# Second expert rows: from a diagonal matmul and VectorE's adds to rows scaled in place on ScalarE and added by transposes on TensorE

## The chip, the cores and the metric

One Trainium2 chip, one of its cores. The metric is the device time of the whole program in microseconds (us). Three runs of the kernel before took 3595.38, 3599.61 and 3599.94 us, median 3599.61.

## What is computed

One decoder layer over 1024 prompt rows and 64 sample rows of 1024 numbers: a norm and projections, a pooling mixer, attention with forget gates (prompt, and sample rows against a paged cache), a gated merge, and an expert layer in which each row picks single neurons. The change lies in the expert layer:

```python
idx = ...                                     # 8 heads x 16 picks of 16384 experts for each row
g = jax.nn.softmax(top_s, axis=-1)
u = peer_u[idx]                               # first rows, 1024 numbers each
a = jax.nn.gelu(einsum('cd,chkd->chk', xc, u), approximate=False)
v = peer_v[idx]                               # second rows, 1024 numbers each
y = einsum('chk,chkd->cd', g * a, v)          # weighted sum of the second rows
```

All of it is in f32. The result is `h + y`, where `h` is the stream ahead of the expert layer.

## The kernel before

The 1088 rows are nine tiles: eight of 128 prompt rows and one (number 4, `S`) of the 64 sample rows, which stands as 128 half rows of picks. The tiles run in three groups, [0, 1], [2, 3, 4] and [5, 6, 7, 8]. Within a group come projections, attention, gates and merge, the output projection and the queries of the expert layer.

A pick is one column of `idx`: for each of a tile's 128 rows one expert. For a pick, POOL starts an indirect DMA that gathers 128 first rows (512 KB) into `ubuf`, a ring of 8 (line 980). VectorE multiplies them with the tile's rows and sums (`dot`, L2408). Eight dots make a group: ScalarE takes Gelu (L1994), VectorE multiplies by the softmax weights in `gw` (L2415). Then 128 second rows are gathered into `vbuf`, a second ring of 8 (L992), and added with their weights.

Work is laid out by slots. Slot n holds the gather and the dot of pick n (0 to 1087), the second rows that `VAT[n]` names (at least 10 slots after their dots), and a piece of whatever else is going on: the next group's stages, the choice of experts for the next tile, or the dense pass. The list is the same for all engines; each runs its own part in program order. POOL, SP, ScalarE and VectorE do the picks of a slot and then its stages; TensorE does the stages first. The table `TAKEN` says how many second rows each stretch of 32 slots takes.

Seven tiles (0, 1, 2, 4, 6, 7, 8) gather second rows, 832 picks in all. Tiles 3 and 5 get theirs in a dense pass (slots 712 to 1086): VectorE builds one-hot matrices (`oh`, L2466 and L2469), ScalarE scales them (`ow`, L1965), TensorE multiplies them (`wm`, L1681), ScalarE copies the result out (`we`, L1977), and TensorE multiplies it with the whole table, which SP loads block by block (`dm`, L1697).

A second row of a gathered tile goes one of two ways, chosen by the planner. On TensorE: ScalarE writes the diagonal matrix of the 128 weights into `dg`, a ring of four (L2004, a slot ahead of its use), and TensorE multiplies it with the 128 x 1024 rows as two matmuls of 512 columns into `pY`, two banks of PSUM, in rows-by-features order (L1724). A 512-column f32 matmul stands as two records in the trace, so a pick has four. On VectorE: one scalar_tensor_tensor adds weight times rows to `acc` (L2429); `acc` starts as `h`. The planner's rule is

```python
OWN = [0, 0, 3, 9, 14, 4, 22, 6, 4, 15, 21, 7, 21, 20, 18, 13, 13, 15, 8, ...]
on_dve = k < 4 or (k > 4 and owed >= 0.5)
```

where k is the pick's number within its tile and `OWN` says how many VectorE takes in each 32 slots. That puts 344 picks on VectorE and 488 on TensorE. At the end of a tile, two slots after its last pick, VectorE adds `pY` to `acc` (`rows_done`, L2441) and SP stores it. A tile's first pick on TensorE waits until the tile before it has been read out of `pY`; the first four picks of a tile are VectorE's for that reason. For the sample tile TensorE first folds its halves together (`fold`, L1705).

## Time and profile before

| | |
|---|---|
| median of three runs | 3599.61 us |
| profiled execution, first to last instruction (its span) | 3496.3 us |
| median less span | 103.3 us |
| TensorE busy | 3015.2 us, 86% |
| VectorE busy | 2640.8 us, 76% |
| ScalarE busy | 833.1 us, 24% |
| POOL busy | 2267.8 us, 65% |
| bytes by DMA | 1261.58 MB, mean 361 GB/s |
| chain of waits that ended last | TensorE 37%, DMA 23%, POOL 17%, VectorE 12%, issue 8% |

The profile gives one execution's span; what lies around it is known only as the difference to the runs' median. Shares of the whole span mix stages that wait for different things, so the rows further down are cut into stages. The stages in us from the span's start: 0 to 290, group 0 alone, without gathers; 290 to 594, first picks and group 1's projections; 594 to 687, its attention; 687 to 835, the sample attention; 835 to 941, gates of group 1; 941 to 1035, its output projection and queries; 1035 to 1474, tile 1's end, group 2's projections and scores; 1474 to 1670, its attention; 1670 to 1845, its gates; 1845 to 2023, output projection and queries; 2023 to 2304, the choice of experts alone; 2304 to the end, the dense pass beside the gathers, whose one-hot part stands at 2304 to 2551 and 2885 to 3149. In `OWN` the stage of 835 to 941 is where VectorE takes all picks, and so are most of 687 to 835 and 1770 to 1925.

### The profile page before, as it was taken

Reading aid. Unit: us, or ns where it says so; the run is one execution under the profiler, and the core shown is the slowest. Engines: PE = TensorE matmul, PEld = TensorE weight load, DVE = VectorE, ACT = ScalarE, POOL = GpSimd, SP = SyncE. Lnnn points to the kernel's source line nnn. Section 1 sums busy time; section 2 is a strip of 40 time slices with the busy share of each in tenths; the row PEclk is TensorE's granted clock in tenths of the full one; section 3 lists DMA queues with packets and bytes.
Section 4 is the critical chain, followed back from the end, with each engine's and each line's share of the span. In section 5 each row is a group of like instructions: output and inputs, shape, how many; then the busy total and the mean of one; then the engine's idle time right before and its main releaser. Section 6 shows DMA issues by size and latency. Waiting matters only on the chain.

```text
span 3496.3 us, 32133 instructions
## 1 busy us (share of the span) xinstructions
PE 3015.2 (86%) x8978; PEld 1535.9 (44%) x8978; DVE 2640.8 (76%) x6158; ACT 833.1 (24%) x2063; POOL 2267.8 (65%) x1942
## 2 busy tenths in 40 slices
PE   7897798899988898888997996559998899989987
PEld 4665344567554443433443431125543344544332
DVE  2217878797778888878998899889966778875566
ACT  2111232422122332143221121125510014530000
POOL 0005644688556657788886677777776666777775
PEclk9898798878998998989998998779999999989998
DMA  6349987999999999999999999999999999999998
GB/s 158 102 146 368 386 287 242 327 399 383 400 336 381 361 400 356 370 370 353 387 384 395 407 384 374 356 382 409 408 409 409 409 408 409 408 396 409 409 409 346
DMA packets 426294, 1261.58 MB, mean 361 GB/s; under 512 B 61063, under 2 KB 106791, under 8 KB 426106
## 3 DMA queue, kind: packets, MB, share of 16 engines
q0 software_dynamic: 276480, 1006.76, 74.2%
q1 hardware_dynamic: 141701, 247.01, 20.5%
q10 hardware_dynamic: 7936, 5.77, 0.5%
q8 instruction: 73, 1.20, 0.1%
q14 instruction: 104, 0.85, 0.1%
HBM read 1230.09 MB, written 29.29 MB: 360 GB/s over the span
## 4 chain that ended last, share of the span: by engine, by line
PE 37%; DMA 23%; POOL 17%; DVE 12%; issue 8%; SPq 2%; ACT 1%; ACTq 0%; POOLq 0%; DVEq 0%
PE pY L1724 9%; POOL ubuf L980 9%; DMA vbuf<-in_peer_v_dram,idx 9%; POOL vbuf L992 7%; DMA ubuf<-in_peer_u_dram,idx 7%; PE pb L1346 5%; PE pb L1592 4%; DVE ubuf L2408 4%; PE pb L1610 4%; PE pb L1697 3%; PE pb L1638 2%; DMA R<-in_w_in_dram 2%; PE pb L1681 2%; DMA R<-c_scratch 2%; DVE acc L2429 1%
## 5 line engine op out<-in xcount | busy, mean ns | idle before, releaser
L980 POOL DMA_INDIRECT ubuf<-in_peer_u_dram,idx x1088 | 1296.8, 1192 | 842.7 <-DVE idx L2392 293.2
L2408 DVE CUSTOM_DVE_ANT_0 ubuf<-ubuf,hnf 128x1024 f32<-128x1024 f32 x946 | 1141.8, 1221 | 278.7 <-DMA ubuf<-in_peer_u_dram,idx 271.2
L992 POOL DMA_INDIRECT vbuf<-in_peer_v_dram,idx x832 | 967.9, 1163 | 371.5 <-issue 219.5
L1724 PE MATMUL pY<-vbuf,dg 128*128 128x512 f32 (+1 forms) x1952 | 1012.2, 650 | 217.5 <-DMA vbuf<-in_peer_v_dram,idx 174.1
L1724 PEld LDWEIGHTS pY<-vbuf,dg 128*128 128x128 f32 (+1 forms) x1952 | 358.2, 197 | 680.7 <-issue 407.5
L2429 DVE SCALAR_TENSOR_TENSOR acc<-vbuf,gw,acc 128x1024 f32<-128x1024 f32 x344 | 441.8, 1284 | 78.7 <-DMA vbuf<-in_peer_v_dram,idx 72.7
L1697 PE MATMUL pb<-R 128*128 128x512 f32 x1024 | 457.8, 596 | 0.4 <-DMA R<-in_peer_v_dram 0.4
L1592 PE MATMUL pb<-R 128*128 128x256 f32 (+2 forms) x1152 | 360.1, 473 | 9.0 <-DMA R<-in_w_in_dram 6.3
L1697 PEld LDWEIGHTS pb<-R 128*128 128x128 f32 x1024 | 197.3, 193 | 250.0 <-issue 248.8
L1592 PEld LDWEIGHTS pb<-R 128*128 128x128 f32 x1152 | 221.2, 193 | 145.6 <-issue 92.8
L1638 PE MATMUL pb<-R 128*128 128x256 f32 (+2 forms) x768 | 250.5, 482 | 9.2 <-DMA R<-in_w_query_dram 8.4
L1994 ACT ACTIVATE eq<-eq 128x8 f32<-128x8 f32 x136 | 28.3, 208 | 921.2 <-DVE eq L2408 920.4
L2004 ACT ACTIVATE dg<-ident,gw 128x128 f32<-128x128 f32 (+1 forms) x488 | 176.6, 385 | 255.2 <-DVE gw L2415 170.7
L1346 PE MATMUL pb<-R 128*128 128x512 f32 (+1 forms) x432 | 196.3, 602 | 7.8 <-DMA R<-in_w_in_dram 6.6
L2408 DVE CUSTOM_DVE_ANT_0 ubuf<-ubuf,pb 128x1024 f32<-128x1024 f32 x142 | 172.1, 1216 | 35.8 <-DMA ubuf<-in_peer_u_dram,idx 34.1
L1638 PEld LDWEIGHTS pb<-R 128*128 128x128 f32 x768 | 149.5, 197 | 100.6 <-issue 66.9
L1681 PEld LDWEIGHTS pb<-R 128*128 128x128 f32 x1024 | 135.9, 200 | 103.6 <-ACT R L1965 77.3
L1681 PE MATMUL pb<-R 128*128 128x64 f32 x1024 | 141.6, 284 | 32.3 <-ACT R L1965 32.2
L1965 ACT ACTIVATE R<-R 128x64 f32<-128x64 f32 x512 | 135.4, 336 | 80.9 <-DVE R L2469 80.3
L1610 PE MATMUL pb<-R 128*128 128x512 f32 (+1 forms) x288 | 129.2, 610 | 9.2 <-DVE R L2292 8.8
L1346 PEld LDWEIGHTS pb<-R 128*128 128x128 f32 (+1 forms) x432 | 78.5, 187 | 105.8 <-issue 102.9
L1994 ACT ACT_TABLE_LOAD x77 | 98.8, 1283 | 1.6 <-issue 0.2
(260 smaller groups left out, 2653.0 us busy)
## 6 DMA issues: line engine op xcount, KB each, us to landing
R<-in_peer_v_dram SPq DMA_DIRECT2D x128, 512.0 KB, 6.8
R<-in_w_in_dram SPq DMA_DIRECT2D x12, 2048.0 KB, 20.2
R<-in_w_in_dram SPq DMA_DIRECT2D x24, 1024.0 KB, 12.2
R<-in_w_query_dram SPq DMA_DIRECT2D x24, 1024.0 KB, 17.0
ubuf<-in_peer_u_dram,idx POOLq DMA_INDIRECT x1088, 10.3
vbuf<-in_peer_v_dram,idx POOLq DMA_INDIRECT x832, 11.4
...
```

Of the source, the lines that this page charges most:

```text
L980: pool.indirect_dma_start(out=ubuf[:, n % RING, :], out_offset=None, in_=peer_u[0], in_offset=bass.IndirectOffsetOnAxis(ap=idx[:, t % NI, ...
L992: pool.indirect_dma_start(out=vbuf[:, v % RING, :], out_offset=None, in_=peer_v[0], in_offset=bass.IndirectOffsetOnAxis(ap=idx[:, t % NI, ...
L1346: ins = pe.matmul(pb[0:rows, 2 + o % 3, :], xnT(g)[:, c, cols(i)], wr[j % 2][:, c, :], start=(c == 0), stop=(c == KD - 1))
L1592: ins = pe.matmul(pb[:, out % 5, 0:N], w_four(x)[:, d % NG, kk * P:(kk + 1) * P], rhs, start=(d == 0), stop=(d == last))
L1610: ins = pe.matmul(pb[0:rows, b0 + half, :], mixedT(g)[:, c, cols(i)], w_rows(12 + c // 2)[:, c % 2, half * 512:(half + 1) * 512], start=(c ...
L1638: ins = pe.matmul(pb[:, 2 * (e % 2) + c, 0:N_[g]], w_cols(x)[:, d, c * P:(c + 1) * P], hnT(g)[:, d, :], start=(d == 0), stop=(d == KD - 1))
L1681: ins = pe.matmul(pb[:, 4, c:c + NB], oh_a[o % OHR][:, a, :], oh_b[o % OHR][:, a, :], start=True, stop=True)
L1697: ins = pe.matmul(pb[:, 2 * j + c, :], dw[j][:, b % NB, :], vr[u % VRR][:, c * 512:(c + 1) * 512], start=(b % NB == 0), stop=(b % NB == NB ...
L1724: ins = pe.matmul(pY[0:rows, half, :], dg[:, CPE[m] % RDG, 0:rows], vbuf[:, v % RING, half * 512:(half + 1) * 512], start=first, stop=(t ! ...
L2004: act.activation(dg[:, CPE[m] % RDG, 0:rows], eye[:, 0:rows], ACT.Copy, scale=gw[:, t % NI, k:k + 1]).then_inc(dg_d, 1)
L2408: dve.tensor_tensor_reduce(ubuf[:, n % RING, :], ubuf[:, n % RING, :], hn, 1.0, 0.0, ALU.mult, ALU.add, dots[:, q % 2, n % GRP:n % GRP + 1 ...
L2429: dve.scalar_tensor_tensor(a, vbuf[:, v % RING, :], gw[:, t % NI, k:k + 1], a, ALU.mult, ALU.add).then_inc(v_dve, 1)
```

## The change

ScalarE no longer builds a diagonal. It multiplies the 128 x 1024 rows by their weights in place in `vbuf`, in the slot of their use, after waiting for their gather. TensorE then takes each 128 x 128 block of the scaled rows as the stationary operand, transposes it against the identity, and accumulates the eight transposes of a pick in `pY`, now in features-by-rows order. At a tile's end ScalarE copies each half of `pY` into `y_half`, TensorE transposes the half back into `pY` (four transposes), and only then VectorE adds it to `acc`; `rows_done` and the store move one slot later. `OWN` is all zeros and the first five picks of a tile are VectorE's, so VectorE has 35 picks and TensorE 797. Three semaphores go and three come; `c_one` is counted on `c_hr` instead. `TAKEN` and the gathers' order are the same.

```diff
-    RING, LAG, GRP, RDG = 8, 10, 8, 4
+    RING, LAG, GRP = 8, 10, 8
...
-    OWN = [0, 0, 3, 9, 14, 4, 22, 6, 4, 15, 21, 7, 21, 20, 18, ...]
+    OWN = [0] * 35
...
-            on_dve = k < 4 or (k > 4 and owed >= 0.5)
+            on_dve = k < 5 or (k > 5 and owed >= 0.5)
...
-        dg = sb("dg", [P, RDG, P])
+        y_half = sb("y_half", [P, 4, P])
...
+        pYt = pY[:].rearrange("p a (c t) -> p (a c) t", t=P)
...
# TensorE
+                def turn_back(t, half):
+                    pe.wait_ge(yc_d, 2 * AO[t] + half + 1)
+                    for c in range(4):
+                        to = slice(c * P, (c + 1) * P)
...
+                            ins = pe.matmul(pY[:, half, to], y_half[:, c, :], ident[:], start=(c == 0), stop=(c == 3),
+                                            is_transpose=True, skip_group_check=True)
+                    if t != S or half == 0:
+                        ins.then_inc(yt_d, 1)
...
                 def picks(n):
-                    if n == VEND[S] + 1:
+                    for t in GATHERED:
+                        for half in range(2):
+                            if n == VEND[t] + 1 + half:
+                                turn_back(t, half)
+                    if n == VEND[S] + 2:
                         fold()
...
                 def weigh(m):
...
-                    pe.wait_ge(v_in[v % RING], 16 * (v // RING + 1))
-                    pe.wait_ge(dg_d, CPE[m] + 1)
-                    for half in range(2):
-                        ins = pe.matmul(pY[0:rows, half, :], dg[:, CPE[m] % RDG, 0:rows],
-                                        vbuf[:, v % RING, half * 512:(half + 1) * 512],
-                                        start=first, stop=(t != S and CPE[m] + 1 == CPE[ENDS[t]]))
+                    pe.wait_ge(vs_d, CPE[m] + 1)
+                    for c in range(KD):
+                        ins = pe.matmul(pYt[:, c, :], vbuf[:, v % RING, c * P:(c + 1) * P], ident[:],
+                                        start=(first and c % 4 == 0), stop=(last and c % 4 == 3), is_transpose=True, skip_group_check=True)
                     ins.then_inc(v_pe, 1)
...
# ScalarE
-                    for m in VAT.get(n + 1, ()):
+                    for t in GATHERED:
+                        for half in range(2):
+                            if n == VEND[t] + 1 + half:
+                                act.wait_ge(v_pe, CPE[ENDS[t]])
+                                if AO[t] or half:
+                                    act.wait_ge(yt_d, 2 * AO[t] + half)
+                                act.activation(y_half[:].rearrange("p c t -> p (c t)"), pY[:, half, :], ACT.Copy
+                                               ).then_inc(yc_d, 1)
+                    for m in VAT.get(n, ()):
                         if ON_PE[m]:
...
                             act.wait_ge(w_d, m // GRP + 1)
-                            if CPE[m] >= RDG:
-                                act.wait_ge(v_pe, CPE[m] - RDG + 1)
-                            act.activation(dg[:, CPE[m] % RDG, 0:rows], eye[:, 0:rows], ACT.Copy,
-                                           scale=gw[:, t % NI, k:k + 1]).then_inc(dg_d, 1)
+                            act.wait_ge(v_in[v % RING], 16 * (v // RING + 1))
+                            act.activation(row, row, ACT.Copy, scale=gw[:, t % NI, k:k + 1]).then_inc(vs_d, 1)
...
# VectorE
-                        if t in AO and n == VEND[t] + 2:
+                        if t in AO and n == VEND[t] + 3:
                             rows_done(t)
```

Line numbers after the change are larger by one to 24: the gates' matmuls go from L1592 to L1593, the output projection's from L1610 to L1611; the picks on TensorE go from L1724 to L1744 and on ScalarE from L2004 to L2029, the turn back is L1713, its copies L2021.

Where it moves instructions, first on TensorE at the gates of group 1, which in the kernel before hold no pick of TensorE's:

```order
L1567 MATMUL pb<-R 128x16
L1592 MATMUL pb<-R 128x320 x192
L1610 MATMUL pb<-R 128x512 x32
L1623 MATMUL pb<-ident,R 128x128 x8
L1724 MATMUL pY<-vbuf,dg 128x512 x2
```

and the same place after the change, where L1744 are the transposes of a pick:

```order
L1568 MATMUL pb<-R 128x16
L1593 MATMUL pb<-R 128x320 x18
L1744 MATMUL pY<-ident,vbuf 128x128 x8
L1593 MATMUL pb<-R 128x320 x18
L1744 MATMUL pY<-ident,vbuf 128x128 x8
L1593 MATMUL pb<-R 128x320 x12
L1744 MATMUL pY<-ident,vbuf 128x128 x8
L1593 MATMUL pb<-R 128x320 x6
L1744 MATMUL pY<-ident,vbuf 128x128 x8
```

The 192 matmuls of the gates stood without a break; now a pick's eight transposes stand after every 6 to 18 of them. On ScalarE at the same gates, L1895 is the gates' sigmoid and L1994 the Gelu of a group of picks; before:

```order
L1895 ACT_TABLE_LOAD
L1895 ACTIVATE R<-pb 128x320 x4
L1994 ACT_TABLE_LOAD
L1994 ACTIVATE eq<-eq 128x8
L1895 ACT_TABLE_LOAD
L1895 ACTIVATE R<-pb 128x320 x3
```

and after, where L1914 is the sigmoid, L2013 the Gelu and L2029 the scaling of a pick's rows:

```order
L1914 ACT_TABLE_LOAD
L1914 ACTIVATE R<-pb 128x320
L2029 ACTIVATE vbuf<-vbuf,gw 128x1024
L1914 ACTIVATE R<-pb 128x320
L2029 ACTIVATE vbuf<-vbuf,gw 128x1024 x3
L1914 ACTIVATE R<-pb 128x320
L2029 ACTIVATE vbuf<-vbuf,gw 128x1024
L1914 ACTIVATE R<-pb 128x320
L2013 ACT_TABLE_LOAD
L2013 ACTIVATE eq<-eq 128x8
```

The sigmoids now stand in a queue with the scalings, each of which waits for its gather. At the end of tile 0 (slot 272) ScalarE's program reads as follows after the change; L1947 copies queries and L1963 scores out of PSUM:

```order
L2029 ACTIVATE vbuf<-vbuf,gw 128x1024
L1947 ACTIVATE R<-pb 128x2x320
L2021 ACTIVATE y_half<-pY 128x512
L1963 ACTIVATE s_sb<-pb 128x256
L2021 ACTIVATE y_half<-pY 128x512
```

Two copies that wait for TensorE stand there between the stages; nothing stood there before.

## Rows read from the trace of the kernel before

**Rows 1.** prices of the forms, by line and shape; count, busy us, mean ns, idle before

```profile
L2429 DVE SCALAR_TENSOR_TENSOR acc<-vbuf,gw,acc 128x1024 f32<-128x1024 f32 x344 | 441.8, 1284 | 78.7 <-DMA vbuf<-in_peer_v_dram,idx 72.7 <-DVE gw L2415 0.4
...
L2004 ACT ACTIVATE dg<-ident,gw 128x128 f32<-128x128 f32 x433 | 160.2, 391 | 253.7 <-DVE gw L2415 170.7 <-PE pY L1724 81.7 <-issue 0.3
...
L1904 ACT ACTIVATE R<-R 128x1024 f32<-128x1024 f32 x8 | 8.5, 1057 | 64.1 <-DVE R L2298 64.1
```

**Rows 2.** TensorE in order of time: start us, us, line, count

```profile
752.09 1.10 PE L1525 MATMUL pb<-ident,R 128*128 128x128 f32 x8
753.02 0.96 PE L1565 MATMUL pb<-R 128*128 128x16 f32 x8
...
1305.82 1.88 PE L1724 MATMUL pY<-vbuf,dg 128*128 128x512 f32 x4
1307.54 1.02 PE L1385 MATMUL pb<-R 128*128 128x512 f32 x2
```

**Rows 3.** TensorE in order of time, 660 to 667 us

```profile
660.68 1.94 PE L1525 MATMUL pb<-ident,R 128*128 128x128 f32 x8 [2.66 <-DMA R<-in_cache_k_dram]
662.41 3.62 PE L1724 MATMUL pY<-vbuf,dg 128*128 128x512 f32 x4
```

**Rows 4.** stages: length, busy us (count) of PE, PEld, DVE, ACT, POOL; clock, DMA, GB/s

```profile
290.00:594.00 304.00, 246.69 (x718) 126.19 (x717) 252.84 (x806) 82.51 (x185) 169.43 (x150) 0.88 0.92 329
687.00:835.00 148.00, 142.76 (x678) 104.35 (x677) 133.81 (x261) 39.13 (x61) 121.41 (x79) 0.72 1.02 388
835.00:941.00 106.00, 100.14 (x366) 68.97 (x365) 74.89 (x115) 19.15 (x29) 69.83 (x58) 1.00 1.03 407
1035.00:1474.00 439.00, 392.17 (x1061) 188.23 (x1059) 383.71 (x995) 106.94 (x238) 305.23 (x268) 0.94 1.01 375
1474.00:1670.00 196.00, 160.27 (x417) 64.74 (x418) 156.11 (x307) 72.18 (x131) 158.48 (x124) 0.90 1.01 363
1670.00:1845.00 175.00, 170.78 (x405) 75.27 (x403) 159.82 (x339) 39.97 (x68) 139.50 (x107) 1.00 1.00 386
1845.00:2023.00 178.00, 155.99 (x377) 72.23 (x378) 150.26 (x342) 35.00 (x64) 118.06 (x99) 0.90 1.03 401
2384.00:2551.00 167.00, 161.75 (x662) 93.17 (x661) 150.75 (x376) 93.27 (x308) 128.51 (x127) 0.99 1.03 408
2551.00:2885.00 334.00, 304.18 (x707) 132.26 (x706) 230.98 (x490) 28.69 (x82) 238.36 (x200) 0.98 1.03 409
```

**Rows 5.** the same, of instructions on vbuf alone: PE, PEld, DVE, POOL

```profile
290.00:594.00 304.00, 97.14 (x176) 36.27 (x176) 5.14 (x4) 54.06 (x51) 0.88 0.92 329
687.00:835.00 148.00, 0.00 (x0) 0.00 (x0) 23.13 (x18) 29.98 (x18) 0.72 1.02 388
835.00:941.00 106.00, 0.00 (x0) 0.00 (x0) 28.24 (x22) 24.18 (x22) 1.00 1.03 407
1035.00:1474.00 439.00, 179.42 (x364) 69.88 (x364) 60.38 (x47) 158.72 (x139) 0.94 1.01 375
1474.00:1670.00 196.00, 34.28 (x64) 12.19 (x64) 52.60 (x41) 71.88 (x58) 0.90 1.01 363
1670.00:1845.00 175.00, 20.99 (x44) 8.11 (x44) 39.79 (x31) 56.87 (x40) 1.00 1.00 386
1845.00:2023.00 178.00, 7.52 (x16) 3.04 (x16) 36.11 (x28) 41.02 (x35) 0.90 1.03 401
```

**Rows 6.** chain of waits, 1035 to 1474 us, shares by line

```profile
by line: PE pY L1724 17.9%; PE pb L1346 15.9%; PE pb L1638 6.9%; issue 5.4%; DMA R<-c_scratch 5.2%; POOL vbuf L992 5.0%; DMA out_dram<-R 4.9%; DMA R<-in_x_prompt_dram 4.9%; POOL ubuf L980 4.7%; PE pb L1385 3.9%; PE pb L1449 2.8%; DMA ubuf<-
```

**Rows 7.** all engines in order of time, 836.5 to 837 us

```profile
836.51 1.28 DVE L2429 SCALAR_TENSOR_TENSOR acc<-vbuf,gw,acc 128x1024 f32<-128x1024 f32 x1 [0.74 <-DMA vbuf<-in_peer_v_dram,idx]
836.88 1.73 POOL L980 DMA_INDIRECT ubuf<-in_peer_u_dram,idx  x1 [0.30 <-issue]
```

**Rows 8.** stage of 747.8 to 768.3 us, columns as in rows 4

```profile
747.80:768.30 20.50, 18.90 (x121) 13.00 (x120) 18.77 (x36) 4.87 (x9) 16.08 (x12) 1.00 1.02 386
```

**Rows 9.** all engines, the last microseconds

```profile
3488.11 3.78 PE L1724 MATMUL pY<-vbuf,dg 128*128 128x512 f32 x4 [0.85 <-DMA vbuf<-in_peer_v_dram,idx]
```

More of the change, by code:

```diff
@@ L646, in build @@
     VEND = {t: VSLOT[ENDS[t] - 1] for t in GATHERED}
+    assert all(VSLOT[m] > VEND[a] + 2 for a, t in zip(GATHERED, GATHERED[1:]) for m in range(START[t], ENDS[t]) if ON_PE[m])
     CPE, CDV = [0], [0]
@@ L862, in build @@
         skb = [pb[:, 5, :], pY[:, 0, :], pY[:, 1, :], pb[:, 5, :]]
-        c_sel, c_hr, c_one, gain_in, ones_out, sk_in, skT_d, skT_c = (
-            sem(x) for x in ("c_sel", "c_hr", "c_one", "gain_in", "ones_out", "sk_in", "skT_d", "skT_c"))
+        c_sel, c_hr, gain_in, ones_out, sk_in, skT_d, skT_c = (
+            sem(x) for x in ("c_sel", "c_hr", "gain_in", "ones_out", "sk_in", "skT_d", "skT_c"))
         dve_s, act_s = sem("dve_s"), sem("act_s")
@@ L907, in build @@
         v_in = [sem(f"v_in{k}") for k in range(RING)]
-        u_used, v_pe, v_dve, gel_d, w_d, dg_d, y_d = (
-            sem(x) for x in ("u_used", "v_pe", "v_dve", "gel_d", "w_d", "dg_d", "y_d"))
+        u_used, v_pe, v_dve, gel_d, w_d, vs_d, yc_d, yt_d, y_d = (
+            sem(x) for x in ("u_used", "v_pe", "v_dve", "gel_d", "w_d", "vs_d", "yc_d", "yt_d", "y_d"))
         hnf_in = [sem("hnf_in0"), sem("hnf_in1")]
@@ L1015, in consts_b @@
                     sp.dma_start(gqk[:, 1, :], k_norm_g.to_broadcast([P, DH])).then_inc(gain_in, 16)
-                    sp.wait_ge(c_one, 1)
+                    sp.wait_ge(c_hr, 1)
                     for k in range(2):
@@ L1285, in picks @@
                             acc_load(t)
-                        if t in AO and n == VEND[t] + 3:
+                        if t in AO and n == VEND[t] + 4:
                             sp.wait_ge(y_d, AO[t] + 1)
@@ L1499, in lb @@
                     if gg == 0:
-                        pe.wait_ge(c_hr, 2)
+                        pe.wait_ge(c_hr, 3)
                         pe.wait_ge(mx_d, SCN[g])
@@ L1699, in dm @@
                     ins.then_inc(dm_d, 1)
+                def turn_back(t, half):
+                    pe.wait_ge(yc_d, 2 * AO[t] + half + 1)
+                    for c in range(4):
+                        to = slice(c * P, (c + 1) * P)
+                        if t == S:
+                            for e in range(2):
+                                ins = pe.matmul(pY[0:TS, half, to], y_half[:, c, e * TS:(e + 1) * TS], ident[:],
+                                                start=(c == 0 and e == 0), stop=False, is_transpose=True,
+                                                skip_group_check=True)
+                        else:
+                            ins = pe.matmul(pY[:, half, to], y_half[:, c, :], ident[:], start=(c == 0), stop=(c == 3),
+                                            is_transpose=True, skip_group_check=True)
+                    if t != S or half == 0:
+                        ins.then_inc(yt_d, 1)
                 def fold():
@@ L2159, in pool @@
                         if gg == 0:
-                            dve.wait_ge(c_hr, 1)
+                            dve.wait_ge(c_hr, 2)
                         step(dve.tensor_tensor(fix[:, 0:w - 1], src[:, PAD:PAD + w - 1], rcnt[:, 0:w - 1], ALU.mult))
@@ L2488, in picks @@
                     for t in range(NT + 1):
-                        if t in AO and n == VEND[t] + 2:
+                        if t in AO and n == VEND[t] + 3:
                             rows_done(t)
-                dve.memset(R4[:, 0:SEQ], 1.0).then_inc(c_one, 1)
+                dve.memset(R4[:, 0:SEQ], 1.0).then_inc(c_hr, 1)
                 step(dve.memset(i16[:, :, 0:1], 0))
```

19 lines of the change are left out of this document (8 added, 11 removed).

## The prediction

> **What bounds the kernel now.** I read the stage table first, since the shares of the whole span mix stages: engines' busy time, granted clock and gathered bytes, stage by stage [rows 4]. From 2384 us on the transfers run at 408 to 409 GB/s with a DMA share of 1.03, and that is the highest rate of any stage: this part waits for bytes, and relief of an engine cannot shorten it. Between 290 and 2023 us the rate is 329 to 407 GB/s, and the limits differ. TensorE is busy 100.1 of 106 us in the gates of group 1 and 170.8 of 175 us in those of group 2, at full clock. In the sample attention (687 to 835) TensorE and VectorE are both over 90% busy, at a clock of 0.72. In the attention of group 2 (1474 to 1670) POOL is the limit: 124 instructions take 158.5 us, and with 0.30 us of issue ahead of each [rows 7] that is 158.5 + 124 x 0.30 = 196 us, the whole stage. From 1035 to 1474 no engine is full; there the chain of waits names TensorE's picks first, 17.9% of it [rows 6].
>
> Then the count of picks by stage, from the instructions on `vbuf` alone [rows 5]: four TensorE records are one pick, one VectorE instruction is one pick. VectorE's picks sit where TensorE is full: 18, 22, 41, 31 and 28 in the five stages named or following, against 0, 0, 16, 11 and 4 on TensorE. From 290 to 594 and 1035 to 1474 it is the reverse: 44 and 91 on TensorE, 4 and 47 on VectorE.
>
> **Prices.** A pick on TensorE before: 1305.82 to 1307.54, 1.72 us at full clock [rows 2]. Eight transposes of the same form (128 x 128, f32, against the identity) are in the trace in the sample attention: 752.09 to 753.02, 0.93 us, taken as 0.92 for a run of them [rows 2]. At the low clock eight take 662.41 - 660.68 = 1.73 us [rows 3]. So a pick that was already on TensorE gets 0.80 us shorter, and one that comes from VectorE adds 0.92 us there and takes 1.28 us off VectorE [rows 1]. ScalarE pays 1.06 us for 128 x 1024 in place, by its nearest row, where the diagonal cost 0.39 [rows 1]. That accumulating transposes cost what these do is not in the trace; the form is the same, so I use their price, and as bounds the 0.92 and the 1.73 us.
>
> Over the run VectorE loses 309 picks, 397 us. TensorE saves 488 x 0.80 = 390 us and gains 309 x 0.92 = 284 us. Both totals fall, but not in the same places.
>
> **The sum, stage by stage.** Where TensorE is full it gets more:
> - 687 to 835: 18 picks x 0.92 = 16.6 us, at the mixed clock up to 25; TensorE's idle time there is 5.2 us. VectorE gets 23 us back, and it too was near full. From 0 to +20; I take +10.
> - 835 to 941: 22 x 0.92 = 20.2 us against 5.9 us of idle time. From +8 to +14; I take +13, since the gates' matmuls stand back to back.
> - 1670 to 1845: 31 x 0.92 - 11 x 0.80 = 19.7 us against 4.2 us. From 0 to +16; I take +14.
> - 1845 to 2023: 28 x 0.92 - 4 x 0.80 = 22.6 us against 22 us of idle time. From 0 to +20; I take +5.
>
> Together +42. Where TensorE's picks were already many it gets less:
> - 290 to 594: 44 x 0.80 = 35 us off TensorE, which is busy 247 of 304 us; VectorE, 253 us busy, keeps its picks (its first five of tile 0, one more than before). From -20 to 0; I take -10.
> - 1035 to 1474: TensorE's picks are 17.9% of 439 us on the chain, 79 us. Their part that goes is 0.80/1.72 of it, 37 us. 42 of VectorE's 47 come over (five stay, for tile 1), 39 us, of which about half lies on the chain, as TensorE's lines make up about half of it. From -36 (439 x 375/409 = 402 us, what the bytes need) to 0; I take -18.
> - 1474 to 1670: 36 come over; TensorE gets 36 x 0.92 - 16 x 0.80 = +20 us and stands at 180 of 196 us, still under. POOL paces, and it is slowed by VectorE's long instructions: the gather at 836.88 took 1.73 us beside a scalar_tensor_tensor that ended at 837.79 [rows 7], where POOL's mean from 2384 to 2551, a stage without any, is 128.5/127 = 1.01 us [rows 4]. Fewer such instructions let it issue sooner. From -22 (363/409 of 196) to 0; I take -6.
>
> Together -34. Beside them:
> - Six tile ends within the body: ScalarE waits for TensorE's last pick, copies a half (0.6 us, about half of the 1.06), TensorE turns it (0.46), and again. 2.1 us each, half on the path: +6. Behind ScalarE's waiting copies stand the queries' and scores' copies, and for those VectorE's choice waits. From 0 to +13.
> - The end: the last pick on TensorE took 3491.93 - 3488.11 = 3.8 us at low clock, by the wait of the add behind it [rows 9]. Now a scaling (1.06), eight transposes (1.73) and two copies with turns (2 x 1.47) follow the last landing: 5.7 us. +2, with semaphores +3.
> - The one-hot stages: the picks on TensorE halve, so it does less, and some time at the low clock may cost: +4, from 0 to +50 (below).
> - ScalarE there: 93.3 us of 167, and 63 picks x 0.67 = 42 us more, 135 us: under the stage, hidden behind the bytes. If that cover were gone it would hold up the one-hot scaling.
> - `c_one` on `c_hr`, the store a slot later, `y_half` for `dg`: nothing; they lie at the start or behind `rows_done`.
>
> Sum: +42 - 34 + 6 + 3 + 4 = +21 us. The profiled execution's span is 3496.3 us, so 3517; with the 103.3 us by which the median of the runs (3599.61) exceeds it, 3620.6.
>
> **Rivals.**
> *Faster: VectorE and the gathers decide, not TensorE.* TensorE's busy share holds waits, so its added picks would find room, and POOL, freed of 309 long VectorE instructions, would issue sooner. Then 1035 to 1474 and 1474 to 1670 fall to what the bytes need (-36, -22), 1670 to 1845 likewise (-175 x 23/409 = -10), 290 to 594 by 10, and the four full stages add nothing: -78 + 13 of the rest = -65, 3535; with half of it, 3567. It decides if 1670 to 1845 comes out under 175 us. For it: POOL's row beside VectorE's, and rows 6. Against: 170.8 of 175 us busy at full clock. The Trainium skill, "SBUF — State Buffer", Who interferes with whom, says that a VectorE instruction with two SBUF inputs contends with a GpSimd instruction that reads SBUF, through the shared read interface; the 1.73 us beside the 1.28 us agrees. By that rule alone the gain would be this rival's.
>
> *Much slower: the clock.* With transposes for 512-column matmuls TensorE might lose the full clock in the one-hot stages. There a pick would cost 1.73 us instead of 0.92 and the 64-wide matmuls about twice as much: from 2384 to 2551, 63 x 1.73 = 109, and the 161.8 - 63 x 1.72 = 53 us of the rest become 107, 216 us against 167: +49, and nearly as much again in the second half: +90, 3711; with half the time at low clock, 3665. Against: from 747.8 to 768.3, a stretch of transposes and small matmuls, the clock was 1.00 all through, 2.4 GHz [rows 8]; for: 0.72 in 687 to 835 with TensorE busy 143 of 148 us [rows 4]. The Trainium skill, "TensorE: Matmul & The Clock Gate", Part 4: PE-mode transpose, says that the full clock doesn't engage for transpose-mode, which isn't counted as busy in the same way. Rows 8 disagree, though matmuls stand between; by that rule this rival would be the likeliest.
>
> *No difference:* the gathers, at a DMA share of 1.0 in most stages, hide losses and gains alike: 3600.
>
> **Chances.** About 0.2% of 3600, 7 us, is what a measurement of this kernel tells from no change. My forecast, 3620 with its own range 3600 to 3650, has 0.45; faster 0.30; the clock 0.10; no difference 0.15. Slower by more than 7 us is most of the forecast and all of the clock, 0.53; faster by more than 7 us the rival and a little of the others, 0.32; within, 0.15. The range, taking the unknown prices from both sides, is 3555 to 3690: to the middle of the faster rival, and past half of the clock's.
>
> **What would show it.** In the changed profile: a pick's eight transposes every 0.9 us at full clock; ScalarE's scaling at 1.05 us; VectorE with 35 adds; the stretch from the first to the last gates' matmul of group 1 some 13 us longer and that of group 2 some 14; group 2's attention and 1035 to 1474 shorter; from the dense pass on the same length at 408 GB/s. I am wrong if the gates don't grow, if POOL's gathers get so short that the stages before 2023 shrink together, or if the clock in the one-hot stages falls well below 0.9.

## The result and the profile after

The changed kernel took 3659.5 us (median of 5 runs, 3649.5 to 3692.2), the kernel before 3599.6: ratio 1.0181, 95% interval 1.0143 to 1.0219. So +60 us where +21 was forecast: slower, as forecast, by nearly three times as much. 3659.5 lies inside the stated range (3555 to 3690), which is wide, and outside the forecast's own (3600 to 3650). On another chip the same pair gave 3640.3 and 3580.1, ratio 1.018 (1.0151 to 1.021).

One thing about the base: the profiled execution behind [rows 4], span 3496 us, was quicker than any timed run of before (3569 us or more), and those lie only 1.8 us over their spans, so the 103 us called "median less span" stood inside the stages of an ordinary execution. Before is therefore read from a second profile (e1_before, span 3590.3), its stages in the order of [rows 4], the last line the second one-hot stretch; length, busy us (count) of PE, PEld, DVE, ACT, POOL, then granted clock, DMA share, GB/s:

```profile
291.00:597.00 306.00, 245.36 (x714) 125.67 (x714) 252.12 (x805) 82.78 (x185) 170.35 (x149) 0.88 0.92 326
690.00:838.00 148.00, 143.01 (x668) 104.44 (x667) 133.62 (x263) 39.08 (x60) 121.60 (x78) 0.70 1.01 388
838.00:948.00 110.00, 102.79 (x376) 70.91 (x375) 75.14 (x115) 19.59 (x30) 70.63 (x59) 1.00 1.02 397
1042.00:1491.00 449.00, 399.26 (x1062) 190.08 (x1060) 384.47 (x993) 106.91 (x238) 311.78 (x272) 0.92 1.01 375
1491.00:1702.00 211.00, 167.79 (x403) 66.64 (x403) 155.46 (x306) 69.83 (x128) 161.31 (x116) 0.82 0.89 318
1702.00:1879.00 177.00, 177.00 (x420) 78.12 (x418) 160.17 (x340) 42.48 (x70) 140.46 (x109) 1.00 1.01 386
1879.00:2055.00 176.00, 154.07 (x379) 71.48 (x379) 150.13 (x342) 34.93 (x64) 119.77 (x100) 0.92 1.03 404
2435.00:2627.00 192.00, 166.90 (x665) 97.24 (x664) 149.67 (x376) 87.92 (x305) 125.24 (x124) 0.94 0.93 341
2627.00:2965.00 338.00, 314.39 (x728) 137.14 (x727) 231.24 (x492) 33.09 (x92) 235.70 (x204) 0.97 1.02 406
2965.00:3244.00 279.00, 237.72 (x888) 132.83 (x887) 211.37 (x451) 117.18 (x401) 192.79 (x181) 0.93 0.99 376
```

The same stretches (same slots) in the changed kernel, from the profile taken on the second chip (span 3634.4):

```profile
292.00:598.00 306.00, 223.39 (x881) 145.26 (x880) 254.15 (x807) 114.10 (x183) 169.03 (x149) 0.79 0.92 326
697.00:847.00 150.00, 148.64 (x811) 110.53 (x810) 111.58 (x242) 57.79 (x79) 109.92 (x78) 0.81 1.00 378
847.00:966.00 119.00, 118.76 (x545) 88.04 (x544) 48.90 (x93) 40.85 (x50) 66.40 (x58) 1.00 0.98 368
1063.00:1510.00 447.00, 366.73 (x1781) 244.77 (x1779) 335.64 (x952) 221.22 (x285) 308.68 (x270) 0.90 1.01 371
1510.00:1723.00 213.00, 172.71 (x728) 98.12 (x727) 112.47 (x270) 118.02 (x164) 142.58 (x120) 0.89 0.92 327
1723.00:1920.00 197.00, 196.23 (x735) 107.04 (x734) 122.44 (x308) 86.63 (x106) 130.04 (x110) 1.00 0.98 360
1920.00:2104.00 184.00, 174.93 (x636) 94.92 (x635) 116.43 (x313) 68.59 (x91) 116.40 (x102) 0.98 1.00 388
2482.00:2666.00 184.00, 139.06 (x911) 129.02 (x910) 150.21 (x375) 133.39 (x304) 123.30 (x124) 0.81 0.97 355
2666.00:3001.00 335.00, 311.65 (x1286) 180.47 (x1285) 172.85 (x443) 125.21 (x141) 218.06 (x202) 0.98 1.02 406
3001.00:3287.00 286.00, 204.54 (x1277) 179.40 (x1276) 208.17 (x449) 186.74 (x408) 198.00 (x184) 0.82 0.98 373
```

Line by line: the four stretches in which the changed kernel's TensorE is busy for 95% of the time or more, most of its picks there having come from VectorE, grew (148 to 150, 110 to 119, 177 to 197, 176 to 184: +39); the other lines stand within 3 us but for the one-hot stretches, -8 and +7. These two executions lie only 44 us apart, not 60: they ran on different chips, and before was quicker on the second (median 3580 there, 3592 for the execution of e1_before). TensorE's time in 1042:1491 fell by 33 us and VectorE's by 49, and the stretch kept its length. In the first profile of the changed kernel (span 3690.4) the fifth line took 240 us and the second 164.

The prices came out near the forecast, but for ScalarE's. TensorE in order of time in the gates of group 1, start us, us, line, count:

```profile
869.78 1.04 PE L1744 MATMUL pY<-ident,vbuf 128*128 128x128 f32 x8
870.65 3.44 PE L1593 MATMUL pb<-R 128*128 128x320 f32 x12
873.93 1.04 PE L1744 MATMUL pY<-ident,vbuf 128*128 128x128 f32 x8
874.80 5.55 PE L1593 MATMUL pb<-R 128*128 128x320 f32 x20
```

Eight accumulating transposes: 0.87 us from start to start, where 0.92 was forecast and the two matmuls of [rows 2] took 1.72. By group, count, busy us, mean ns, idle before:

```profile
L2029 ACT ACTIVATE vbuf<-vbuf,gw 128x1024 f32<-128x1024 f32 x797 | 893.2, 1141 | 548.3 <-DMA vbuf<-in_peer_v_dram,idx 479.8 <-issue 58.2 <-DVE gw L2439 7.4
...
L2453 DVE SCALAR_TENSOR_TENSOR acc<-vbuf,gw,acc 128x1024 f32<-128x1024 f32 x35 | 45.0, 1286 | 4.1 <-DMA vbuf<-in_peer_v_dram,idx 4.0
```

VectorE has 35 adds left; a scaling takes 1.14 us, not the 1.06 of [rows 1], and ScalarE stands 480 us in front of it waiting for gathered rows.

### The profile page after: what moved, and what is told of

It reads as the page before. It is cut to its first block, busy times and chain, and to the rows that moved or that the text cites. A ratio compares the mean times of both kernels' runs of the same rounds, so it can differ in the third digit from the quotient of the medians.

```text
span 3690.4 us, 40658 instructions
## 1 busy us (share of the span) xinstructions
PE 3003.8 (81%) x13466; PEld 2021.6 (55%) x13466; DVE 2263.2 (61%) x5849; ACT 1541.2 (42%) x2386; POOL 2191.1 (59%) x1942
## 4 chain that ended last, share of the span: by engine, by line
PE 49%; DMA 15%; issue 11%; POOL 7%; ACT 7%; DVE 5%; another core or an unknown queue 3%; SPq 3%; ACTq 0%; DVEq 0%; POOLq 0%
PE pY L1744 11%; PE pb L1593 9%; DMA vbuf<-in_peer_v_dram,idx 8%; PE pb L1698 6%; PE pb L1347 5%; POOL ubuf L981 5%; PE pb L1611 3%; ACT vbuf L2029 3%; POOL vbuf L993 3%; PE pb L1682 3%; ACT R L1984 2%; PE pb L1639 2%; DMA ubuf<-in_peer_u_dram,idx 2%; DVE ubuf L2432 2%
## 5 line engine op out<-in xcount | busy, mean ns | idle before, releaser
L981 POOL DMA_INDIRECT ubuf<-in_peer_u_dram,idx x1088 | 1261.3, 1159 | 942.9 <-DVE eq L2432 340.4
L1744 PE MATMUL pY<-ident,vbuf 128*128 128x128 f32 x6376 | 951.3, 302 | 366.7 <-ACT vbuf L2029 280.5
L993 POOL DMA_INDIRECT vbuf<-in_peer_v_dram,idx x832 | 926.7, 1114 | 541.2 <-PE pY L1744 281.0
L1744 PEld LDWEIGHTS pY<-ident,vbuf 128*128 128x128 f32 x6376 | 828.2, 158 | 582.0 <-ACT vbuf L2029 322.6
L2029 ACT ACTIVATE vbuf<-vbuf,gw 128x1024 f32<-128x1024 f32 x797 | 893.0, 1141 | 560.9 <-DMA vbuf<-in_peer_v_dram,idx 487.2
L1593 PE MATMUL pb<-R 128*128 128x256 f32 (+2 forms) x1152 | 367.5, 474 | 2.0 <-DMA R<-in_w_in_dram 0.8
L1698 PEld LDWEIGHTS pb<-R 128*128 128x128 f32 x1024 | 186.4, 192 | 195.7 <-issue 195.7
L1593 PEld LDWEIGHTS pb<-R 128*128 128x128 f32 x1152 | 217.6, 193 | 116.9 <-issue 76.4
L1639 PE MATMUL pb<-R 128*128 128x256 f32 (+2 forms) x768 | 257.2, 487 | 5.7 <-issue 4.6
L1682 PE MATMUL pb<-R 128*128 128x64 f32 x1024 | 175.0, 328 | 78.2 <-ACT R L1984 67.2
L1682 PEld LDWEIGHTS pb<-R 128*128 128x128 f32 x1024 | 165.7, 245 | 92.4 <-ACT R L1984 76.1
L1639 PEld LDWEIGHTS pb<-R 128*128 128x128 f32 x768 | 148.5, 200 | 85.1 <-issue 60.5
L2013 ACT ACTIVATE eq<-eq 128x8 f32<-128x8 f32 x136 | 28.1, 207 | 291.5 <-DVE eq L2432 249.3
L2490 DVE TENSOR_TENSOR R<-iota,R 128x512 f32<-128x512 f32 x128 | 88.5, 691 | 83.9 <-PE pb L1682 40.9
L1611 PE MATMUL pb<-R 128*128 128x512 f32 (+1 forms) x288 | 128.4, 601 | 2.0 <-DVE R L2316 1.6
L1963 ACT ACTIVATE s_sb<-pb 128x256 f32<-128x256 f32 (+1 forms) x72 | 27.2, 377 | 215.3 <-PE pb L1658 144.0
```

What stands on the lines that cost most here:

```text
L981: pool.indirect_dma_start(out=ubuf[:, n % RING, :], out_offset=None, in_=peer_u[0], in_offset=bass.IndirectOffsetOnAxis(ap=idx[:, t % NI, ...
L993: pool.indirect_dma_start(out=vbuf[:, v % RING, :], out_offset=None, in_=peer_v[0], in_offset=bass.IndirectOffsetOnAxis(ap=idx[:, t % NI, ...
L1593: ins = pe.matmul(pb[:, out % 5, 0:N], w_four(x)[:, d % NG, kk * P:(kk + 1) * P], rhs, start=(d == 0), stop=(d == last))
L1611: ins = pe.matmul(pb[0:rows, b0 + half, :], mixedT(g)[:, c, cols(i)], w_rows(12 + c // 2)[:, c % 2, half * 512:(half + 1) * 512], start=(c ...
L1639: ins = pe.matmul(pb[:, 2 * (e % 2) + c, 0:N_[g]], w_cols(x)[:, d, c * P:(c + 1) * P], hnT(g)[:, d, :], start=(d == 0), stop=(d == KD - 1))
L1682: ins = pe.matmul(pb[:, 4, c:c + NB], oh_a[o % OHR][:, a, :], oh_b[o % OHR][:, a, :], start=True, stop=True)
```

## The experiments

Theory A: the loss is TensorE's time for picks that VectorE used to do where TensorE is full. Rivals: B, ScalarE and TensorE wait for each other in the new form (B2: through buffers and ScalarE's order); C, the clock of the one-hot stages. e1 to e4 ran on one chip, e5 to e8 on a second, e9 to e12 on a third, each group beside the kernel before; where two groups meet, ratios to before are compared.

**e1_before**, no edit. 

> The kernel before, unchanged, for a profile and times beside the others. Every theory: 3600 us, the ratio to itself 1.000 within 0.003. What it is for: the profile of before that the prediction read has a span of 3496 us, and the timed runs lie 100 us above it, while the runs of the changed kernel lie 2 us above their spans. If spans are simply longer in most executions, this profile's span is about 3595 us, and it shows in which stages those 100 us stand. Expected: in the memory-bound stretches at the end and in the one-hot stages, as a granted clock below 0.9 there.

Measured: 3594.8 us, ratio 1.0017 (0.9981 to 1.0053), span 3590.3. The 94 us over the first profile stand in the one-hot stretches (slots 704 to 800 +40, 896 to 992 +15), in slots 384 to 448 (+15), in 256 to 384 (+10) and in small pieces. Half of the expectation missed: the memory-bound stretches hold next to nothing of it, and the clock of the two one-hot lines is 0.94 and 0.93, not under 0.9. What differs is the rate of the gathers, 341 GB/s in 2435:2627 against 408 in [rows 4].

**e2_own_back**

```
- OWN = [0] * 35
+ OWN = [0, 0, 3, 9, 14, 4, 22, 6, 4, 15, 21, ...]     # before's
```

> The changed kernel with the table of before for VectorE's picks, and with the rule of before that VectorE keeps four and not five of a tile; the picks that TensorE still has go by the new form (scaling in place, eight transposes). Theory A (the loss is the picks that TensorE took over in the gate stages and the second group's attention): 3595 to 3610 us, the stretches before slot 512 as long as in the kernel before. Theory B (the loss is the new form: ScalarE waits for a row of second picks in order, ahead of its other work, and TensorE waits for ScalarE): 3630 to 3650, and the one-hot stages (slots 704 to 800 and 896 to 992) as long as in the changed kernel, about 290 and 285 us. Theory C (the clock in the one-hot stages falls with the transposes): the same 3630 to 3650, with a granted clock of 0.8 or less there.

(Only the table went back; the rule of five picks stayed as the changed kernel has it, against the words above.) Measured: 3597.1 us, ratio 1.0003 (0.9978 to 1.0028). Its stretches 1042:1491, 1491:1702, 1702:1879 and the first one-hot line:

```profile
1043.00:1493.00 450.00, 342.88 (x1431) 214.96 (x1429) 384.75 (x996) 176.52 (x241) 313.20 (x272) 0.85 1.01 375
1493.00:1699.00 206.00, 153.24 (x471) 71.14 (x472) 154.38 (x304) 81.87 (x130) 164.75 (x116) 0.80 0.92 327
1699.00:1873.00 174.00, 169.08 (x468) 79.86 (x466) 159.44 (x338) 52.39 (x71) 134.64 (x109) 0.99 1.01 385
2427.00:2614.00 187.00, 136.68 (x915) 126.90 (x914) 149.91 (x374) 134.29 (x305) 125.91 (x123) 0.82 0.95 348
```

A is borne out, B and C fall as theories of the whole loss: with the split of before the new form costs nothing. But it gains nothing either: TensorE was relieved of 399 - 343 = 56 us in the first line, and the stretch is 450 us, was 449. That is the point on which the forecast failed.

**e3_diag_all**

```
- OWN = [0, 0, 3, 9, 14, 4, 22, ...]     # the kernel before
+ OWN = [0] * 35
```

> The kernel before, with its old form (ScalarE writes a diagonal, two matmuls), but with the table of VectorE's picks set to zero, so that TensorE has nearly all of them. Theory A: slower than the changed kernel, 3670 to 3720 us, since a pick by two matmuls costs TensorE 1.7 us where eight transposes cost 0.9. Theory B: the gate stages longer, but the one-hot stages and the second group's attention not, 3610 to 3640. Theory C: as B, with the granted clock of the one-hot stages as in the kernel before, above 0.85.

Measured: 3909.3 us, ratio 1.0879 (1.0815 to 1.0943). A's direction, about three times its size. The same slots as 1042:1491 and 1702:1879:

```profile
1101.00:1590.00 489.00, 459.21 (x1240) 219.46 (x1239) 335.32 (x953) 125.44 (x286) 298.70 (x272) 0.97 0.95 343
1820.00:2051.00 231.00, 231.00 (x548) 102.20 (x547) 122.32 (x308) 54.04 (x105) 126.26 (x108) 1.00 0.86 301
```

So the new form is the cheaper one for this split: of the 311 us that the split costs by diagonals it takes 250 back. It has nothing to take back from the split that before had.

**e4_scale_late**

```
- def program(stages, picks, stages_first=False):
+ def program(stages, picks, stages_first=False, last=lambda n: None):
      ...
+     last(n)                            # behind the slot's stages
- for m in VAT.get(n, ()): ...scale      # in ScalarE's picks(n)
+ def scalings(n): the same loop         # program(..., picks, last=scalings)
```

> The changed kernel, with ScalarE's scalings of a slot placed behind the slot's own stages in ScalarE's order, and not ahead of them; nothing else. A scaling that waits for its gathered row then no longer holds back ScalarE's work of the same slot. Theory A: no change, 3660 us. Theory B: 20 to 45 us less, 3615 to 3640, most of it in the second group's attention (slots 384 to 448) and the one-hot stages, where TensorE's waits for ScalarE's one-hot work go down by half. Theory C: within 10 us of the changed kernel, granted clock in the one-hot stages still 0.8.

Measured: 3833.5 us, ratio 1.0664 (1.0599 to 1.0729): 174 us slower than the changed kernel. TensorE's group for picks in the changed kernel (e5_after), then TensorE's and ScalarE's groups here:

```profile
L1744 PE MATMUL pY<-ident,vbuf 128*128 128x128 f32 x6376 | 945.5, 301 | 367.8 <-ACT vbuf L2029 287.4 <-issue 68.0 <-DVE acc L2465 11.1
L1745 PE MATMUL pY<-ident,vbuf 128*128 128x128 f32 x6376 | 1013.3, 317 | 580.2 <-ACT vbuf L2031 487.2 <-issue 92.2
L2031 ACT ACTIVATE vbuf<-vbuf,gw 128x1024 f32<-128x1024 f32 x797 | 890.5, 1141 | 498.8 <-DMA vbuf<-in_peer_v_dram,idx 439.0 <-issue 39.4 <-DVE gw L2441 17.8
```

TensorE waits 487 us for scalings instead of 287, and its in-order stages wait with it: slots 704 to 800 take 322 us (276), 896 to 992 332 (286), 384 to 448 262 (213). None of the three theories had this. B had the wait the wrong way round: what counts is not ScalarE's stages behind the scaling, but TensorE's picks behind ScalarE. Of the two orders the changed kernel's is the better one.

**e5_after**, no edit. 

> The changed kernel as it is, for a second profile and for times on the same chip as the next three. Every theory: 3650 to 3670 us. The first profile of it is of an execution of 3692 us, 32 above its median; this one should lie near 3660 and show which stretches carry the loss in an ordinary execution. Theory A (picks moved to TensorE where it is full): against e1_before some +25 us in slots 128 to 256, +20 to +30 in slots 448 to 576, and the rest of the +60 in slots 384 to 448; the one-hot stages within 10 us. Theory C (the clock): the one-hot stages carry over 30 us of it.

Measured: 3640.3 us, ratio 1.018; its profile is shown above. Slots 128 to 256 +15 and 448 to 576 +28, the one-hot stages -11 and +7, slots 384 to 448 only +2, where A expected the rest of the loss. C falls. In 384 to 448 the first profile showed +29, this one does not.

**e6_own_gates**

```
- OWN = [0] * 35
+ OWN = before's in windows 3 to 7 and 14 to 17, else 0
```

> The changed kernel, with VectorE's own picks of the table of before only where both gate stages run (windows 3 to 7 and 14 to 17 of 32 slots, 107 of its 349), zero elsewhere. Theory A, loss by TensorE's time in stages where it is busy all the time: slots 96 to 256 and 448 to 576 as long as in e2_own_back (448 and 351 us), the rest as in the changed kernel, so 3660 less some 35 to 55: 3605 to 3625 us. Theory B2 (the loss is that ScalarE's work waits for gathered rows, wherever the picks are): 3640 or more, since the second group's attention and the one-hot stages keep it.

(The table's sums are 114 of 343, and 155 in e9; the expectations miscounted.) Measured: 3597.1 us, ratio 1.0053 (1.003 to 1.0075), 43 us less than the changed kernel. Lines 2, 3 and 6 of the stage table:

```profile
692.00:843.00 151.00, 147.75 (x675) 108.65 (x674) 133.62 (x261) 39.35 (x61) 121.08 (x77) 0.68 1.00 374
843.00:949.00 106.00, 100.43 (x368) 69.25 (x367) 75.28 (x115) 19.15 (x29) 69.51 (x59) 1.00 1.03 400
...
1711.00:1895.00 184.00, 182.69 (x584) 91.95 (x582) 147.13 (x328) 64.19 (x84) 133.03 (x111) 1.00 0.98 371
```

Two thirds of the loss stand in these two parts, slots 96 to 256 and 448 to 576, as A has it; the gates themselves come back from 119 and 197 us to 106 and 184.

**e7_own_attn**

```
+ OWN = before's in windows 12 and 13, else 0
```

> The changed kernel, with VectorE's own picks of the table of before only in the second group's attention (windows 12 and 13, slots 384 to 448; 41 picks), zero elsewhere. In that stretch no engine of the changed kernel is busy over 0.76. Theory A, only full engines count: within 10 us of the changed kernel, 3650 to 3665 us. Theory B2 (there the picks hold up the stage's work by ScalarE's order and by buffers that TensorE frees late): 25 to 35 us less, 3625 to 3635, and slots 384 to 448 in some 210 us where the changed kernel took 241.

Measured: 3619.4 us, ratio 1.0113 (1.0058 to 1.0167), 21 us less. Nearer B2's forecast by the times, but its four runs lie between 3608 and 3641, and its profile (of a 3631 us run) doesn't place the gain: slots 384 to 448 took 221 us, between the 213 and 241 of the changed kernel's two profiles. Its interval meets the changed kernel's (1.0151 to 1.021), so by itself this run shows little; e9 below shows more.

**e8_gather_early**

```
- for m in VAT.get(n, ()):          # POOL's second gathers
+ for m in VAT.get(n + 1, ()):
```

> The changed kernel, with the second gathers issued by GpSimd one slot earlier (those of slot n + 1 behind the first gather of slot n); nothing else. ScalarE's wait for the gathered row (487 us idle ahead of L2029 in the changed kernel's profile) then starts later or ends sooner. Theory A: within 10 us of the changed kernel. Theory B2: 15 to 40 us less, and the idle time ahead of L2029 down by 100 us or more. Against both: if GpSimd then waits for a vbuf buffer that TensorE has not freed, its first gathers come later and the kernel is slower by 10 to 60 us.

Measured: 3637.5 us, ratio 1.0153 (1.0121 to 1.0185): 3 us under the changed kernel. ScalarE's wait did shrink:

```profile
L2029 ACT ACTIVATE vbuf<-vbuf,gw 128x1024 f32<-128x1024 f32 x797 | 888.4, 1140 | 385.7 <-DMA vbuf<-in_peer_v_dram,idx 340.9 <-issue 23.5 <-DVE gw L2439 19.6
```

139 us less waiting and no time that can be told: that much of the largest wait on ScalarE's list was off the path.

**e9_both**

```
+ OWN = before's in windows 3 to 7 and 12 to 17, else 0
```

> The changed kernel with VectorE's own picks of the table of before in both stretches of e6 and e7 (windows 3 to 7 and 12 to 17, 148 of its 349 picks), zero elsewhere. If the two losses add (43 and 21 us on the chip of the last runs), the whole loss of 60 is gone: ratio to the kernel before 0.995 to 1.003, and no gain is left, since e2_own_back gained nothing by the new form. Rival (the new form gains where VectorE keeps no picks at the start and in the memory-bound stretches, which e2 gave back): 0.985 to 0.995, faster than both kernels.

Measured, 12 runs: 3601.2 us, ratio 1.0005 (0.998 to 1.0029). The losses of e6 and e7 add up to the whole, and nothing is left over; the rival is out. e9 lies 17 us under e6 by the ratios, and the intervals just miss each other: the 41 picks of the second group's attention do cost time. Of all versions run none that computes everything beats the kernel before.

**e10_half_transposes**

```
- for c in range(KD):
+ for c in range(KD) if first or last else (0, 1, 4, 5):
```

> The changed kernel with four of a pick's eight transposes left out (but for the first and the last pick of a tile), so half of each row is not added: a pick costs TensorE 0.46 us and not 0.92 at the full clock. Theory T (TensorE's time for picks decides in the gate stages alone): slots 96 to 256 shorter by 15 to 25 us and 448 to 576 by 20 to 35, the other stretches within 5 us, 3595 to 3615 us on a chip where the changed kernel takes 3655. Rival (it decides wherever picks are many, as the forecast's gains assumed): slots 0 to 96, 256 to 384 and 384 to 448 shorter too, by 60 us in all, 3540 to 3560.

Measured: 3618.2 us, ratio 1.0072 (1.0049 to 1.0096). Lines 3, 4, 6 and 8 of the stage table:

```profile
848.00:961.00 113.00, 112.03 (x466) 80.08 (x465) 48.77 (x93) 41.43 (x52) 64.63 (x59) 1.00 1.01 384
1057.00:1501.00 444.00, 346.45 (x1249) 204.75 (x1248) 335.05 (x954) 221.34 (x284) 306.04 (x267) 0.80 1.00 371
...
1725.00:1902.00 177.00, 175.80 (x554) 87.00 (x553) 122.51 (x307) 86.86 (x105) 129.64 (x110) 1.00 1.03 400
...
2461.00:2648.00 187.00, 138.43 (x657) 125.55 (x657) 149.96 (x375) 133.31 (x304) 124.85 (x125) 0.55 0.96 353
```

Theory T holds in the gates: 119 to 113 and 197 to 177, both under the 115 to 121 and 187 to 201 of the six profiles with whole picks there (both of the changed kernel, e7, e8, e11, e12). The long stretch went from 447 to 444, so the rival is out. The one-hot stage keeps its length (184 and 187) at a granted clock of 0.55 instead of 0.81; why is told below. Two misses: slots 128 to 192 got longer, 160 us at 0.67 against 150 at 0.81, so 96 to 256 lost only 3; and 384 to 448 took 224 us, not 213.

**e11_half_scaling**

```
- act.activation(row, row, ACT.Copy, scale=...)
+ act.activation(row[:, 0:D // 2], row[:, 0:D // 2], ACT.Copy, scale=...)
```

> The changed kernel with ScalarE scaling only half of each second row in place (512 of 1024 columns), so the other half is added unweighted: 0.55 to 0.63 us and not 1.05 for ScalarE. The wait for the gathered row stays. Theory T: no stretch changes by over 5 us, the time within 10 us of the changed kernel. Rival S (ScalarE's time decides in the second group's attention and the one-hot stages): slots 384 to 448 shorter by 15 us, 704 to 800 and 896 to 992 by 10 to 20 us each, 3605 to 3625 where the changed kernel takes 3655.

Measured: 3645.6 us, ratio 1.0146 (1.0104 to 1.0188), intervals overlapping with the changed kernel's. A scaling of half the columns took 715 ns (550 to 630 were expected), so 338 us went off ScalarE for nothing that can be told. Rival S is out: slots 384 to 448 took 223 us and 704 to 800 took 282.

**e12_half_rows**

```
- out=vbuf[:, v % RING, :], in_=peer_v[0],
+ out=vbuf[:, v % RING, 0:D if v < RING else D // 2],
+ in_=peer_v[0] if v < RING else peer_v[0].rearrange("r (a d) -> (r a) d", a=2),
```

> The changed kernel with second gathers of half rows (but for the first eight): 2 KB and not 4 KB per index, so half of each row is that of an earlier pick and the gathered half another one. 808 gathers then move 0.25 MB each and not 0.5, 206 MB less of 1262. Theory M (where no engine is full, gathers decide, by their bytes or their landing): slots 256 to 384 (446 us in e5_after) shorter by 20 to 40, the one-hot stages (276 and 286) by 15 to 30 each, the memory-bound stretches (334 and 348) by 10 to 30 each until TensorE is the bound there, the gate stages not at all: 3500 to 3580. Rival (TensorE and ScalarE, or the stages' own chains, decide there): 256 to 384 and the one-hot stages within 8 us, 3600 or more.

Measured: 3576.2 us, ratio 0.9956 (0.9928 to 0.9983). Lines 4, 8 and 9 of the stage table:

```profile
1059.00:1502.00 443.00, 363.00 (x1781) 243.14 (x1779) 335.82 (x954) 218.81 (x285) 313.92 (x272) 0.90 0.89 296
...
2470.00:2659.00 189.00, 138.36 (x910) 127.14 (x910) 150.49 (x375) 134.29 (x304) 125.91 (x124) 0.81 0.82 260
2659.00:2955.00 296.00, 290.43 (x1234) 171.64 (x1234) 172.14 (x445) 121.94 (x140) 212.94 (x192) 0.99 0.98 366
```

Bytes decide where the rate is 406 GB/s (335 to 296, and the last stretch 324 to 295) until TensorE is full there too. In the long stretch and the one-hot stage the rate falls by a fifth or more and the time stays (slots 896 to 992 even took 296 us, not 286): M is right for two stretches and wrong for the ones it was asked about; its total, 3500 to 3580, was met through those two.

## Why the prediction was right in sign and too small

In us, by the prediction's terms; measured is e5_after less e1_before, in brackets the first profile of the changed kernel less e1_before:

| term | forecast | measured |
|---|---|---|
| 687 to 835 | +10 | +2 (+16) |
| 835 to 941 | +13 | +9 (+8) |
| 1670 to 1845 | +14 | +20 (+20) |
| 1845 to 2023 | +5 | +8 (+10) |
| 290 to 594 | -10 | 0 (0) |
| 1035 to 1474 | -18 | -2 (-6) |
| 1474 to 1670 | -6 | +2 (+29) |
| one-hot stages, both stretches | +4 | -1 (+8) |

One pair of executions places 44 of the 60 us, and the length of a stretch changes by 10 us and more from one profile to the next. The kept profiles together do better: us from the first dot of a stretch to the first behind it, four profiles with these picks on TensorE by transposes against four with VectorE's adds there. Slots 128 to 256 hold the sample attention, group 1's gates, its output projection and its queries, 384 to 448 the attention of group 2, 448 to 576 its gates, output projection and queries.

| slots | picks on TensorE | VectorE's adds kept | means differ by |
|---|---|---|---|
| 128 to 256 | first profile 381, e5 367, e7 375, e8 375 | e1 352, e2 355, e6 351, e9 355 | 21 |
| 384 to 448 | first profile 241, e5 213, e6 223, e8 223 | e1 211, e2 206, e7 221, e9 213 | 12 |
| 448 to 576 | first profile 382, e5 381, e7 371, e8 374 | e1 353, e2 352, e6 361, e9 359 | 21 |

So 54 of the 60 us stand there, and the second group's attention has a part that the pair above hides.

**Right: TensorE full, +42.** Measured +39 (+54), and 42 in the first and last line of the table over eight profiles. In 1702:1879, where TensorE had no idle time, 45 picks at 0.87 us for 12 at 1.72 make 18.5 us more, and the stretch grew by 20; in 838:948, 22 x 0.87 = 19 us met 7 us of idle time, and it grew by 9. e6 takes 43 us away by the table alone, and e10 halves the price and gives 6 and 20 us back in the gates. So the sign was no luck.

**Failed: "where TensorE's picks were already many it gets less", -34.** Measured -0 (+23): nothing of the 34 us came, and the forecast fell short by 39. (The rest is two errors against each other: the second group's attention cost 12 to 17 us where -6 was booked, and of the +13 for the tile ends, the end and the one-hot stages next to nothing is to be seen.) For 1035 to 1474, the largest part, the step took each pick's 0.80 us as time on the path in the share that the chain of waits gave TensorE's lines [rows 6]; for 290 to 594 it took 10 of 35 us because TensorE was busy 247 of 304. The five kernels with 1042:1491 at different prices show what that share is worth. The instructions on `vbuf` alone, PE, PEld, DVE, ACT (only where it scales), POOL, for e10, e2, changed (e5), before (e1) and e3:

```profile
1057.00:1501.00 444.00, 98.37 (x542) 76.69 (x543) 6.40 (x5) 147.70 (x134) 161.59 (x138) 0.80 1.00 371
1043.00:1493.00 450.00, 110.51 (x728) 96.16 (x728) 60.46 (x47) 101.36 (x91) 168.45 (x141) 0.85 1.01 375
1063.00:1510.00 447.00, 143.99 (x1072) 127.86 (x1071) 6.40 (x5) 147.57 (x133) 165.22 (x140) 0.90 1.01 371
1042.00:1491.00 449.00, 181.78 (x364) 70.54 (x364) 60.49 (x47) 160.62 (x141) 0.92 1.01 375
1101.00:1590.00 489.00, 253.90 (x538) 101.36 (x539) 5.12 (x4) 153.58 (x140) 0.97 0.95 343
```

TensorE's time for picks and the length:

| | TensorE on picks, us | stretch, us |
|---|---|---|
| e10, 134 picks, four transposes | 98 | 444 |
| e2, 91, eight transposes | 111 | 450 |
| changed, 134, eight transposes | 144 | 447 |
| before, 91, diagonals | 182 | 449 |
| e3, 134, diagonals | 254 | 489 |

Flat up to 182 us; only at 254 does the stretch grow, with TensorE busy 459 of 489 us. Before stood on the flat part; a chain names who came last each time, not who would be last next. Nor does the stretch move with ScalarE's scaling (e11: 446), with the second gathers' bytes (e12: 443) or with VectorE's share (47 picks in e2, 5 in the changed kernel); it grew to 465 where scalings came late (e4). What sets it, its own stages' order and waits or the first gathers with their dots, wasn't taken apart and is open.

**Failed: POOL as the limit of 1474 to 1670.** The gathers did get shorter, as the faster rival needed: POOL's mean there went from 161.31/116 = 1.39 us to 142.58/120 = 1.19, and with VectorE's adds put back it is 164.75/116 = 1.42 in e2 and 161.82/124 = 1.30 in e7. The Trainium skill, "SBUF — State Buffer", Who interferes with whom, says that a VectorE instruction with two SBUF inputs contends with a GpSimd instruction that reads SBUF; these means agree, if a gather's issue is such an instruction. The stretch did not get shorter. The chain of waits of it, before (second profile) and changed:

```profile
by line: PE pb L1494 19.1%; PE pb L1477 17.1%; issue 14.5%; POOL ubuf L980 11.3%; POOL vbuf L992 9.2%; PE pb L1592 6.8%; DMA vbuf<-in_peer_v_dram,idx 6.0%; DMA qc<-q_scratch 3.6%; DMA R<-c_scratch 3.4%; PE pY L1724 3.3%; ACT L1994 1.2%; DVE
```

```profile
by line: PE pb L1478 21.3%; PE pb L1495 19.9%; PE pY L1744 16.9%; issue 8.3%; ACT vbuf L2029 7.0%; PE pb L1593 4.7%; DMA R<-c_scratch 3.8%; PE pb L1505 3.7%; DMA R<-R 2.2%; ACT L2013 1.8%; DVE R L2236 1.6%; PE pb L1658 1.3%; DMA qc<-q_scrat
```

POOL's 20.5% have left the list, and TensorE's picks and ScalarE's scalings stand in their place, 3.3 to 23.9%. In the quick profile that the prediction read, POOL had 48.4% of this chain; in an ordinary execution it was less of a limit from the start. The picks moved here cost time (e6 against e9), but the new names on the chain don't say what: with half the transposes (e10) the stretch took 224 us, with half the scaling (e11) 223. That stays open. The rival's test, 1670 to 1845 under 175 us, came out at 197.

**Right for a wrong reason: the one-hot stages.** +4 was forecast, -1 measured. ScalarE's 133 of 184 us did stay hidden (107 in e11, and the stage 185), but not behind bytes, as e12 shows. A clock well below 0.9 there was to be a sign of being wrong, and it came: 0.94 fell to 0.81, and to 0.55 in e10. The much slower rival's price is real too. The one-hot matmuls of the stage, 53 us in e1 at 0.94, took in e5 and in e10:

```profile
2482.00:2666.00 184.00, 64.23 (x387) 60.91 (x386) 0.81 0.97 355
2461.00:2648.00 187.00, 85.24 (x389) 82.29 (x389) 0.55 0.96 353
```

But TensorE's time for picks fell meanwhile, from 126 us to 84 and 64, so it was busy 167, 139 and 138 us of 192, 184 and 187: the shorter picks paid for the clock, and the stage kept its length. (The quick first profile of before took 167 us here; no profile of the changed kernel was that quick.) The Trainium skill, "TensorE: Matmul & The Clock Gate", Part 4: PE-mode transpose, has it that the full clock doesn't engage for transposes. The trace agrees only in that the clock fell when they came, 0.94 to 0.81; against it, 847:966, with 22 picks by transposes among its matmuls, stood at 1.00, and with half the transposes left out the clock was lower still.

The tile ends (+6) and the end (+3; slots 1087 on took 23 us, 21 before) are too small to be told apart. Memory-bound from slot 800: 335 and 338 us, as forecast.
